# Opening of an eight-core encoder step: x blocks in the weight queue, three FFN tiles by quarters, and the second block's norm ahead

### Which function is being tuned?

```python
def rmsnorm(x, g):
    xf = x.astype(jnp.float32)
    y = xf * lax.rsqrt(jnp.mean(xf * xf, axis=-1, keepdims=True) + EPS)
    return (y * g.astype(jnp.float32)).astype(x.dtype)

def modulate(h, shift, scale):
    return h * (1 + scale[:, None, :]) + shift[:, None, :]

def swiglu(h, w_in, w_out):
    a, b = jnp.split(h @ w_in, 2, axis=-1)
    return (jax.nn.silu(a) * b) @ w_out

def encoder_layer(x, c, ...):
    mod = jax.nn.silu(c) @ w_ada + b_ada                               # (B, 9D)
    sh1, sc1, gt1, sh2, sc2, gt2, sh3, sc3, gt3 = jnp.split(mod, N_MOD, axis=-1)
    h = modulate(rmsnorm(x, g_ffn1), sh1, sc1)
    x = x + 0.5 * gt1[:, None, :] * swiglu(h, w_ffn1_in, w_ffn1_out)
    h = modulate(rmsnorm(x, g_mix), sh2, sc2)
    z = h @ w_in                                                       # (B,T,IN_COLS)
    ...
    x = x + gt2[:, None, :] * (m @ w_out)
    h = modulate(rmsnorm(x, g_ffn2), sh3, sc3)
    x = x + 0.5 * gt3[:, None, :] * swiglu(h, w_ffn2_in, w_ffn2_out)
```

### What does the change do?

The order of loads and of the steps of the opening is changed; what is computed stays the same.

- x of tb 0 stays on SyncE's queue, ahead of everything but c. The biases and gains of the modulation (BADA, G3) get a semaphore of their own, so that the quarters' sums no longer wait for the small constants of the convolution.
- x of tb 1 to 4 moves to GpSimd's queue, and no load of the opening waits for an earlier one to land. The order on that queue is: quarters 0 and 1, w1i tiles 0, 1, 2, quarter 2, tile 3, quarter 3, x of tb 1, tiles 4, 5, 6, x of tb 2, tile 7, x of tb 3 and 4. Before it was: quarters 0 and 1, tiles 0 and 1, quarters 2 and 3, tile 2, then (after x of tb 1) tiles 3 to 7.
- Three tiles instead of two are computed in the steps by k-slice, in six banks. Slices 0 and 1 come after quarter 1, slices 2 and 3 after quarter 2, and slices 4 to 7 after quarter 3.
- The squares of tb 0 are split between ScalarE and VectorE, and the Silu table is loaded on ScalarE by a dummy activation after the norm of tb 0.
- For tb 1 the squares go ahead of tile 3 of tb 0, the stat behind it, four of the eight mods ahead of tile 4 and four ahead of tile 5. Tile 0 of tb 1 then takes its k-slices one by one as the mods finish, and tile 6 of tb 0 is done late, among the tiles of tb 1.

```diff
--- before.py
+++ after.py
@@ -90,6 +90,7 @@
 ADA_AT = {8: 2, 12: 3, 13: 4, 14: 5, 15: 6, 16: 7, 17: 8}
 JB1, JB2 = 7, 4
 SQS_OF = (0, 1, 0, 1, 2)
+FIRST_A, FIRST_B = (0, 1, 6), (2, 3, 7)
 S_BANKS, O_BANKS = [0, 1, 2], [3, 4]
@@ -245,11 +246,11 @@
 
     gates = {}
 
-    def ffn_in(name, j, tb, banks=None):
+    def ffn_in(name, j, tb, banks=None, by_k=False):
         n = cnt["ffn"]
         cnt["ffn"] += 1
         ba, bb = banks or (n % 2, 2 + n % 2)
-        add("ffn", name=name, j=j, tb=tb, n=n, ba=ba, bb=bb, free_a=list(emptied[ba]), free_b=list(emptied[bb]))
+        add("ffn", name=name, j=j, tb=tb, n=n, ba=ba, bb=bb, by_k=by_k, free_a=list(emptied[ba]), free_b=list(emptied[bb]))
         emptied[ba] = [("act", ("silu", n))]
         emptied[bb] = [("dve", ("gate", n))]
         gates[(name, j, tb)] = n
@@ -312,76 +313,92 @@
 
 
     add("in_c")
-    for q in range(4):
+    add("in_x", tb=0)
+    add("in_mod")
+    add("in_const")
+    for q in (0, 1):
         add("ada_in", q=q)
-        if q == 1:
-            ring.pump(2)
-    add("in_x", tb=0)
-    add("in_const")
     ring.pump(3)
+    add("consts")
+    add("ada_in", q=2)
+    ring.pump(4)
+    add("ada_in", q=3)
     add("in_x", tb=1)
-    add("consts")
+    ring.pump(7)
+    add("in_x", tb=2)
     ring.pump()
-    for tb in (2, 3, 4):
+    for tb in (3, 4):
         add("in_x", tb=tb)
     add("csb")
 
-    cnt["stat"] = 3
+    cnt["stat"] = 1
     for i in range(8):
-        n_sq(0, 0, i)
-    n_stats(0, 0)
-    cnt["stat"] = 1
+        n_sq(0, 0, i, "dve" if i % 2 == 1 else "act")
+    n_stats(0, 0, on_vec=True)
+    add("silu_table")
 
     def ada_slice(q):
-        bank = (4, 5, 6, 4)[q]
-        add("ada_slice", q=q, bank=bank, free=list(emptied[bank]))
-        emptied[bank] = [("dve", ("ada_slice", q))]
-
-    def first_mm(q):
-        for k in (2 * q, 2 * q + 1):
-            add("first", i=k)
-
-    ada_slice(0)
-    n_mod(0, 0, 0)
-    n_mod(0, 0, 1)
-    for q in range(1, 4):
-        ada_slice(q)
-        first_mm(q - 1)
+        add("ada_slice", q=q, bank=4, free=list(emptied[4]))
+        emptied[4] = [("dve", ("ada_slice", q))]
         n_mod(0, 0, 2 * q)
         n_mod(0, 0, 2 * q + 1)
-    first_mm(3)
+
+    def first_mm(k):
+        add("first", i=k)
+
+    ada_slice(0)
+    ada_slice(1)
+    for k in (0, 1):
+        first_mm(k)
+    ada_slice(2)
+    for k in (2, 3):
+        first_mm(k)
+    ada_slice(3)
+    for k in range(4, 8):
+        first_mm(k)
     add("first_out")
-    for j in range(2):
+    for j in range(3):
         gates[("w1i", j, 0)] = j
-        emptied[j] = [("act", ("silu", j))]
-        emptied[2 + j] = [("dve", ("gate", j))]
-    cnt["ffn"] = 2
+        emptied[FIRST_A[j]] = [("act", ("silu", j))]
+        emptied[FIRST_B[j]] = [("dve", ("gate", j))]
+    cnt["ffn"] = 3
     add("ones")
-    many = lambda what, lo, hi: [(what, k) for k in range(lo, hi)]
-    pre = [[[], [], many("sq", 0, 8), [], many("mod", 0, 2), many("mod", 2, 5), many("mod", 5, 8), []],
-           [many("sq", 0, 4), many("sq", 4, 8), [], many("mod", 0, 3), many("mod", 3, 6), many("mod", 6, 8), [], []]]
-
-    def ahead(tb, j):
-        for what, i in pre[tb > 0][j]:
-            if what == "sq":
-                n_sq(0, tb + 1, i, "dve" if tb == 0 and i % 2 == 1 else "act")
-            else:
-                n_mod(0, tb + 1, i)
-
     add("lfc_in", s=0, hf=0)
     add("lfc_in", s=0, hf=1)
+
+    cnt["stat"] = 2
+    for i in range(8):
+        n_sq(0, 1, i, "dve" if i % 2 == 1 else "act")
+    ffn_in("w1i", 3, 0, banks=(4, 5))
+    n_stats(0, 1, on_vec=True)
+    for i in range(4):
+        n_mod(0, 1, i)
+    ffn_in("w1i", 4, 0)
+    for i in range(4, 8):
+        n_mod(0, 1, i)
+    ffn_in("w1i", 5, 0)
+
+    many = lambda what, lo, hi: [(what, k) for k in range(lo, hi)]
+    pre = {1: [[], [], many("sq", 0, 4), many("sq", 4, 8), [], many("mod", 0, 3), many("mod", 3, 6), many("mod", 6, 8)]}
+    pre[2] = pre[3] = [many("sq", 0, 4), many("sq", 4, 8), [], many("mod", 0, 3), many("mod", 3, 6), many("mod", 6, 8),
+                       []]
+
     sums = [(0, 0), (0, 1), (1, 0), (1, 1)]
-    for tb in range(5):
-        for j in range(JB1):
+    for tb in range(1, 5):
+        order = [(j, tb) for j in range(JB1)]
+        if tb == 1:
+            order.insert(JB1 - 1, (JB1 - 1, 0))
+        for n, (j, t_) in enumerate(order):
             if tb < 4:
-                ahead(tb, j)
-            if tb > 0 or j > 1:
-                ffn_in("w1i", j, tb)
-            if tb < 4 and j == (2, 1)[tb > 0]:
-                n_stats(0, tb + 1, on_vec=tb == 0)
-            if tb < 4 and j == JB1 - 1:
-                ahead(tb, JB1)
-            if tb > 0 and j == 0:
+                for what, i in pre[tb][n]:
+                    if what == "sq":
+                        n_sq(0, tb + 1, i)
+                    else:
+                        n_mod(0, tb + 1, i)
+            ffn_in("w1i", j, t_, by_k=(j, t_) == (0, 1))
+            if tb < 4 and n == (4 if tb == 1 else 1):
+                n_stats(0, tb + 1)
+            if n == 0:
                 add("csum", s=sums[tb - 1][0], hf=sums[tb - 1][1])
                 if tb < 3:
                     add("lfc_in", s=1, hf=tb - 1)
...
@@ -1063,6 +1081,8 @@
         c_in = sem("c_in", 16)
         ada_in = [sem("ada%d_in" % q, 16) for q in range(4)]
         x_in = [sem("x%d_in" % t, 16) for t in range(5)]
+        x_back_in = [sem("x%d_back" % t, 16) for t in range(5)]
+        mod_in = sem("mod_in", 16)
         const_in = sem("const_in", 16)
         wf_in = sem("wf_in", 16)
         lfc_in = [sem("lfc%d_in" % i, 16) for i in range(2)]
...
@@ -1145,21 +1165,32 @@
                     ins.then_inc(*pe_done.mark(("ada", kind)))
                 elif k == "first":
                     i = t["i"]
-                    weights_ready(("w1i", 0))
-                    weights_ready(("w1i", 1))
                     pe.wait_ge(act_done, ("mod", 0, 0, i))
-                    for j in range(2):
+                    for j in range(3):
+                        weights_ready(("w1i", j))
                         v = wtile(("w1i", j))
-                        for a in range(2):
-                            ins = mm(PB[2 * a + j][:, 0:512], lhsT=v[:, a, i, :], rhs=H[:, i, 0:512],
+                        for a, banks in ((0, FIRST_A), (1, FIRST_B)):
+                            ins = mm(PB[banks[j]][:, 0:512], lhsT=v[:, a, i, :], rhs=H[:, i, 0:512],
                                      start=i == 0, stop=i == 7)
-                    ins.then_inc(*pe_done.mark(("first", i)))
+                        if i == 7:
+                            ins.then_inc(*pe_done.mark(("first", j)))
                 elif k == "ffn":
                     tb, n_ = t["tb"], t["n"]
                     t0, n = TBS[tb]
                     weights_ready((t["name"], t["j"]))
+                    v = wtile((t["name"], t["j"]))
+                    if t["by_k"]:
+                        for who, key in t["free_a"] + t["free_b"]:
+                            pe.wait_ge(done[who], key)
+                        for i in range(8):
+                            pe.wait_ge(act_done, ("mod", 0, tb, i))
+                            for a, b in ((0, t["ba"]), (1, t["bb"])):
+                                ins = mm(PB[b][:, 0:n], lhsT=v[:, a, i, :], rhs=H[:, i, t0:t0 + n],
+                                         start=i == 0, stop=i == 7)
+                                if i == 7:
+                                    ins.then_inc(*pe_done.mark(("ffab"[0:2] + "ab"[a], n_)))
+                        continue
                     h_ready(0 if t["name"] == "w1i" else 2, tb)
-                    v = wtile((t["name"], t["j"]))
                     for a, b, free in ((0, t["ba"], t["free_a"]), (1, t["bb"], t["free_b"])):
                         for who, key in free:
                             pe.wait_ge(done[who], key)
@@ -1362,10 +1393,14 @@
                     actv(out=xt(i, tb), in_=xt(i, tb), func=AF.Copy, scale=g3v[:, 3, i, 0:1]).then_inc(
                         *act_done.mark(("gain", tb, i)))
                 elif k == "first_out":
-                    act.wait_ge(pe_done, ("first", 7))
-                    for j in range(2):
-                        actv(out=SAB[j][:, 0:512], in_=PB[j][:, 0:512], func=AF.Silu).then_inc(
+                    for j in range(3):
+                        act.wait_ge(pe_done, ("first", j))
+                        if j == 2:
+                            act.wait_ge(dve_done, ("gate", 0))
+                        actv(out=SAB[j % 2][:, 0:512], in_=PB[FIRST_A[j]][:, 0:512], func=AF.Silu).then_inc(
                             *act_done.mark(("silu", j)))
+                elif k == "silu_table":
+                    actv(out=SILU1[:], in_=CF[:, 0:1], func=AF.Silu).then_inc(*act_done.mark("silu_table"))
                 elif k == "ffn":
                     n = TBS[t["tb"]][1]
                     n_ = t["n"]
@@ -1465,7 +1500,7 @@
```

(36 more changed lines are left out.)

### What does the profiler show before the change?

The page is one execution under the profiler, slowest core; times in us unless marked ns, Lnnn a source line. Parts: engine busy times, 40 slices in busy tenths (PEclk is TensorE's granted clock), DMA queues, the critical chain, the costliest instruction groups (busy, mean ns, idle before and its releaser), DMA issues.

```text
span 1855.4 us, 35656 instructions; the slowest of 8 cores (1847.6 to 1855.4 us)
## 1 busy us (share of the span) xinstructions
PE 1783.5 (96%) x13262; PEld 953.5 (51%) x13262; DVE 751.2 (40%) x1403; ACT 764.2 (41%) x1496; POOL 253.0 (14%) x325
## 2 busy tenths in 40 slices
PE   3899999999998999999999999999999999999996
PEld 1345545555454565656565656665445444544443
DVE  1353233222366454545555554544742223312254
ACT  2563100111367566666565666566751110111133
POOL 1012000110247100000000000001610000000043
PEclk7999999999999999999999999999999999999998
DMA  9804603895227232323233322232323210422022
GB/s 175 206 5 63 106 1 50 137 166 86 69 103 170 49 84 36 84 36 85 41 82 60 78 56 68 60 128 47 114 46 57 35 29 1 80 35 45 8 88 106
DMA packets 42384, 137.92 MB, mean 74 GB/s; under 512 B 5570, under 2 KB 7972, under 8 KB 39116
## 3 DMA queue, kind: packets, MB, share of 16 engines
q0 software_dynamic: 25456, 81.03, 26.8%
q1 hardware_dynamic: 16760, 54.62, 8.2%
HBM read 180.18 MB, written 36.22 MB: 117 GB/s over the span
## 4 chain that ended last, share of the span: by engine, by line
PE 91%; DMA 4%; POOL 1%; issue 1%; DVE 1%; ACT 1%; POOLq 0%; DVEq 0%; ACTq 0%; SPq 0%
PE pb L1167 34%; PE pb L1200 21%; PE pb L1189 20%; PE pb L1241 6%; PE pb L1253 4%; PE pb L1213 3%; DMA RG<-w_ada 2%; DMA fd<-RG 1%; PE pb L1244 1%; PE pb L1143 1%; DMA wsall<-w1i 1%; DMA RX<-xT 1%; PE pb L1307 0%; PE pb L1274 0%; PE pb L1292 0%
## 5 line engine op out<-in xcount | busy, mean ns | idle before, releaser
L1167 PE MATMUL pb<-H,wsall 128*128 128x512 bf16 (+1 forms) x3488 | 645.3, 347 | 8.4 <-ACT H L1356 3.3
L1200 PE MATMUL pb<-H,wsall 128*128 128x512 bf16 (+1 forms) x2240 | 494.2, 347 | 4.8 <-ACT RX L1386 4.1
L1167 PEld LDWEIGHTS pb<-H,wsall 128*128 128x128 bf16 x3488 | 312.0, 98 | 339.6 <-issue 14.0
L1444 ACT ACTIVATE RG<-pb 128x512 bf16<-128x512 f32 (+3 forms) x688 | 344.1, 531 | 175.1 <-PE pb L1244 77.2
L1189 PE MATMUL pb<-RG,wsall 128*128 128x512 bf16 (+1 forms) x2080 | 386.2, 347 | 4.8 <-DVE RX L1561 2.9
L1374 ACT ACTIVATE tw<-pb 128x512 bf16<-128x512 f32 (+1 forms) x218 | 115.4, 531 | 600.9 <-PE pb L1167 593.7
L1531 DVE TENSOR_TENSOR RG<-pb,tw 128x512 bf16<-128x512 f32 (+1 forms) x218 | 132.7, 611 | 475.1 <-PE pb L1167 421.2
L1189 PEld LDWEIGHTS pb<-RG,wsall 128*128 128x128 bf16 x2080 | 186.2, 98 | 201.5 <-issue 5.9
L1200 PEld LDWEIGHTS pb<-H,wsall 128*128 128x128 bf16 x2240 | 194.1, 97 | 160.5 <-issue 10.2
L1241 PE MATMUL pb<-RX 68*128 68x512 bf16 (+3 forms) x640 | 215.2, 349 | 2.7 <-ACT RX L1408 2.7
L1253 PEld LDWEIGHTS pb<-RX,RG 128*128 128x128 bf16 x2176 | 139.2, 98 | 107.7 <-issue 7.0
(11 more groups left out here) (132 smaller groups left out, 979.9 us busy)
## 6 DMA issues: line engine op xcount, KB each, us to landing
wsall<-w_in POOLq DMA_DIRECT2D x32, 512.0 KB, 5.8
wsall<-w_ada POOLq DMA_DIRECT2D x28, 512.0 KB, 12.6
wsall<-w1i POOLq DMA_DIRECT2D x22, 512.0 KB, 13.5
wsall<-w2i POOLq DMA_DIRECT2D x22, 512.0 KB, 9.1
RX<-xT SPq DMA_DIRECT2D x4, 2048.0 KB, 11.1
xs<-RX SPq DMA_DIRECT2D x4, 2048.0 KB, 7.9
kT<-RX SPq DMA_DIRECT2D x32, 256.0 KB, 2.1
vo<-RX SPq DMA_DIRECT2D x32, 256.0 KB, 2.2
```

The costliest lines, as they stand in the source:

```text
L1167: ins = mm(PB[b][:, 0:n], lhsT=v[:, a, i, :], rhs=H[:, i, t0:t0 + n], start=i == 0, stop=i == 7)
L1200: ins = mm(PB[b][:, 0:n], lhsT=v[:, t["half"], i, :], rhs=H[:, i, t0:t0 + n], start=i == 0, stop=i == 7)
L1444: actv(out=PT[t["pt"]][:, lo:hi], in_=PB[t["bank"]][:, lo:hi], func=AF.Exp).then_inc(*act_done.mark(("exp", t["n"])))
```

### What were the times without the change?

| | |
|---|---|
| median of 3 runs | 1856.69 us (lowest 1855.17) |
| profiled execution | 1856.93 us, span of the slowest core 1855.4 us |
| TensorE matmul busy | 1783.5 us, 96% of the span |
| VectorE, ScalarE, GpSimd busy | 751.2, 764.2, 253.0 us |
| granted TensorE clock over the span, by core | 0.987 to 0.996 |
| stretch 0 to 18 us: PE busy; clock; DMA share, GB/s | 0.05 us; 1.00; 0.84, 185 |
| stretch 18 to 32 us | 5.04 us; 0.72; 1.07, 172 |
| stretch 32 to 54 us | 15.29 us; 0.55; 0.97, 202 |
| stretch 54 to 67 us | 10.64 us; 0.87; 0.71, 103 |
| stretch 67 to 78 us | 7.61 us; 1.00; 1.00, 252 |
| stretch 78 to 96 us | 17.25 us; 1.00; 0.55, 187 |
| stretch 96 to 160 us | 64.00 us; 1.00; 0.04 and less |

### What happened to the run time?

Run time stayed within half a per cent, up by 0.43%.

The changed kernel takes 1864.45 us (median of 5; the kernel before took 1855.17 in the same comparison), a ratio of 1.0043 with a 95% interval of 1.0031 to 1.0056: 8.0 us slower by the ratio. The prediction was 1855.3 us, with a range from 1847 to 1862. Its sum gives 1.2 us gained, which from the 1856.69 us of before is 1855.5.

The account below looks back on a forecast made before the run. The prediction took the matrix engine as the bound, with transfers setting the pace until about 45 us. Gains of 0.5 and 0.7 us, about 1.2 in all, went with a forecast of 1855.3 us, range 1847 to 1862.

Parts of the forecast that it names:

- Its sum: Opening of the kernel: 0.5 us from seven tiles done sooner plus 0.7 us of later idle, about 1.2 us gained.
- the 8 us of idle time which look open after 52 us: Matrix engine after 52.3 us: idle times of 2.1, 3.3, 2.1 and 0.7 us, 8.2 in all, most turning into other waits.
- PE busy without gaps from 96 us on: Matrix engine after the opening: always busy, so only the first 96 us can give anything.
- 0.7 us of an old wait: Later idle time of the matrix engine, behind the seven tiles: 0.7 us that goes with the change.
- the same kind of chain for block 1: Norm of tb 1: stat at about 65 us, mods ending near 79, one Silu and its table load between them.
- tiles 2 and 3 ahead of quarter 3: Opening loads: two tiles now stand before the last w_ada quarter, which lands near 51.7 us instead of 45.
- a tile ahead of the quarter at 3.4 us: Opening loads: two tiles cost 6.9 us of transfer, about 3.4 us per MB of HBM.
- an argument about clock and transfers ahead of quarter 3: Slow case, 1861 us: idle keeps the clock low through 24 matmuls, 9.7 us for 5.3, and the quarter is 2 us later.

### Why was the prediction wrong?

**What held: the change has won nothing by 95 us.** The prediction said that the 8 us of idle time which look open after 52 us turn into waits on the last quarter of the `w_ada` weights (quarter 3) and on the norm of block 1 (tokens 512 to 1023). A norm is a sum on PE, the matrix engine ("stat"), then Ln and Exp on ScalarE and eight "mod" pairs on VectorE and ScalarE; a tile is 16 matmuls, 3.5 us of PE. It put that quarter near 51.7 us, three finished tiles at about 60, the stat of block 1 at about 65, its last mod near 79 and seven tiles at about 80.5. In the trace of the changed kernel the quarter's sum starts at 50.68, three tiles are done at 59.2, the stat is at 64.64, the last mod ends at 80.0 and the seventh tile at 81.5. These were sums of single rows, and each was within about 1 us. Part of that is luck: the quarter came 1 us early, and from there to the seventh tile it took 30.8 us where 28.8 were forecast. Nor did the 1.2 us that the sum gave as gained come: with the norm of block 2 (next paragraph) moved out of the way, the changed kernel is still 0.8 us behind at 194 us, mean of eight cores. The forecast was set against one core of the kernel before, which at that point is 1.2 us behind the mean of the eight.

**What failed: the step that took the rest of the opening for unchanged.** The prediction called PE busy without gaps from 96 us on and looked for gains and losses ahead of that only; behind 95 us it counted just 0.7 us of an old wait as gained. It laid no chain for the norm of block 2 (tokens 1024 to 1535), although the diff gives it a new place. That is the main cause of the outcome. PE starts on block 2 only after its last mod. Before, the stat of block 2 stood behind the second of block 1's seven tiles; with the change it stands behind the fifth of eight. Three tiles follow, 10.6 us of PE, and the norm takes 15.4 us from the start of those tiles to the last mod. PE waits 1.15 us for a Silu that is held up by three mods and a table load, and 3.72 us for the last mod. Moving only this norm forward in the changed kernel brought a milestone that all versions reach with the same work done (the start of the sums for kind 2, mean of eight cores) from 200.8 to 193.9 us, 6.9 of the 7.8 us lost there, and the time from 1.0043 to 1.0013 times that of the kernel before. Moving only it back in the kernel before made that kernel 0.46% slower. The two waits came out with the same lengths, 1.15 and 3.72 us, in a kernel with another order of loads.

**A term that was missing with it: the clock behind the wait.** After 3.72 us of idle PE the granted clock on the slowest core was 0.50, 1.2 GHz, for 6 us, and two tiles took 9.72 us instead of 7.07. With 14 added matmuls in the wait, whose result is never read, it stayed at full speed and the tiles took 7.07 us; over eight cores that was 2.1 us at the milestone. The Trainium skill, in "TensorE: Matmul & The Clock Gate", part 1, says that the throttled clock is the default state and that activity releases it; by that rule, such matmuls should keep it up, and the trace agrees, 7.07 us for 9.72.

**What made the chain so long.** Ln and Exp need their table, and the next Silu needs another: the two loads cost 1.28 us each, at 97.25 and 103.18 us, in the middle of the chain and on the same engine that finishes the mods. The Trainium skill, in "ScalarE: Activation LUTs", section "What ACT_TABLE_LOAD costs", gives 1283 ns for a load, which the trace shows, and a drain of about 1380 ns with each switch, which it does not: the activation behind the load at 103.18 starts at 104.48. By rows of the kernel before, eight mods at some 0.83 us each, two loads of 1.28, and Ln, Exp and two Silus with their gates at 0.6 to 0.7 each come to about 13 us. That sum could have been made before the run and set against 10.5 us for three tiles. The prediction had even priced the same kind of chain for block 1, 14 us from its stat to its last mod (65 to 79 us; measured 64.6 to 80.0), but not for the next block.

**The late quarter did cost, as forecast, and can be won back.** The prediction named tiles 2 and 3 ahead of quarter 3 as what eats the gain. With tile 3 behind quarter 3 and the norm of block 2 early, the milestone came 3.7 us earlier and the kernel took 1854.7 us for 1855.6 before, ratio 0.9996 (0.9985 to 1.0006). The prediction priced a tile ahead of the quarter at 3.4 us; the sum moved by 2.6 us and everything behind it by 3.7 to 4.2, since the 24 matmuls behind the sum also ran at a higher clock. At the milestone this version is 2.9 us ahead of the kernel before; in its time no gain can be told from zero. The mean span of its eight cores is 2.0 us shorter than before in the execution that was profiled, and only 0.6 us (1849.6 for 1850.2) over all that the ratio counts. Some of the 2.9 us goes behind the milestone, in every version of the changed kernel: from there to the end they take 1658.8 to 1660.1 us, mean of eight cores in one execution each, while the kernel before takes 1657.9, and 1657.5 with its norm late. Which part of the change costs that is open, and so is where the rest goes.

**The range.** It ended at 1862, on an argument about clock and transfers ahead of quarter 3. The outcome lay outside because a whole chain was not priced, not because a priced one spread.

### What carries over to other kernels?

When a change reorders a software pipeline, price every stage whose place in the list changes, also those behind the part that the change is about: from its first operation to its last on the in-order engines, with what stands in line between, against the matmul time left until its consumer. Here three tiles of 3.5 us against a norm of 15.4 us decided the outcome, and the order of the loads, which most of the diff is about, did not. A gap on the matrix engine costs its length and can cost the clock behind it as well: on the slowest core a wait of 3.7 us was a loss of 6.4, over the eight cores one of 5.6.

### What did the runs show of the hardware?

The clock's answer to a gap varies with the moment. In the kernel before, PE was idle for 3.30 us ahead of 77.46 us and the granted clock stayed at 1.00. In the changed kernel a gap of 2.89 us ahead of 76.33 us brought a mean of 0.72 from 76 to 82 us. Behind its gap of 3.72 us, the same on all eight cores, two tiles took 7.07 us on one core, 8.75 on four and 9.72 to 9.90 on three. In one run two cores had the same waits ahead of 601 us, 1.68 and 2.68 us, and a different clock (changed kernel with the norm of block 2 moved forward, core 0, then core 1):

```profile
600.00:605.00 5.00, 4.13 (x33) 2.36 (x34) 0.00 (x0) 3.50 (x9) 2.32 (x7) 1.00 0.07 12
```

```profile
600.00:605.00 5.00, 3.71 (x18) 1.89 (x19) 0.00 (x0) 2.54 (x7) 2.68 (x7) 0.66 0.06 12
```

Core 0 ended at 1851.0 us and core 1 at 1855.6. The cores reached the milestone near 194 us within 0.9 us of each other in that run, and their spans differ by up to 4.9 us: what a change to the opening gains or loses is seen more sharply at a milestone than in the time of the slowest core.
